# Fill slabs spread two to one between key units and recurrence units in a hybrid decoder layer

**Trace summary.** How to read it: one execution, slowest core, us unless ns; L and a number is a source line. 1 busy time by engine, 2 the same in 40 slices (tenths; PEclk the granted TensorE clock), 3 DMA queues, 4 the chain that set the end, 5 groups by cost and what they waited for, 6 DMA issues and landing times.

```text
span 497.5 us, 6698 instructions; the slowest of 8 cores (486.9 to 497.5 us)
## 1 busy us (share of the span) xinstructions
PE 468.7 (94%) x2233; PEld 273.4 (55%) x2233; DVE 187.2 (38%) x221; ACT 180.5 (36%) x228; POOL 53.6 (11%) x81
## 2 busy tenths in 40 slices
PE   5997999999899999999999999989999999999774
PEld 5675465665456555555655578625888863333110
DVE  2866737754776353235112602563111011011102
ACT  4753255566567618123115212372332110001100
POOL 1126621223122202000000000000000000000000
PEclk9999899999999999999999999999999999999999
DMA  7999499998978899999999999889999869999994
GB/s 200 323 258 348 161 307 328 304 282 275 308 239 283 267 320 262 321 339 342 309 323 344 341 303 293 297 259 332 342 324 337 296 186 290 338 351 310 338 336 189
DMA packets 42384, 148.14 MB, mean 298 GB/s; under 512 B 4848, under 2 KB 6256, under 8 KB 42352
## 3 DMA queue, kind: packets, MB, share of 16 engines
q1 hardware_dynamic: 41344, 146.88, 90.5%
q10 hardware_dynamic: 1008, 0.84, 0.7%
HBM read 147.18 MB, written 0.52 MB: 297 GB/s over the span
## 4 chain that ended last, share of the span: by engine, by line
PE 75%; DMA 9%; DVE 5%; issue 3%; SPq 3%; ACT 3%; POOL 2%; DVEq 0%; ACTq 0%; POOLq 0%
PE bank L819 31%; PE bank L809 9%; PE bank L810 9%; PE bank L811 9%; DMA stage<-w_slabs 5%; DMA ring_stages<-w_slabs 3%; PE bank L831 3%; PE bank L844 3%; PE bank L832 3%; PE bank L833 3%; SPq L703 2%; PE bank L859 1%; POOL k_area L757 1%; PE bank L941 1%; DVE rows_area L1321 1%
## 5 line engine op out<-in xcount | busy, mean ns | idle before, releaser
L809 PE MATMUL bank<-act,w_hl 128*128 128x512 f32 x256 | 104.4, 408 | 4.6 <-DVE w_hl L1165 2.5
L810 PE MATMUL bank<-act,w_hl 128*128 128x512 f32 x256 | 100.5, 392 | 0.0
L811 PE MATMUL bank<-act,w_hl 128*128 128x512 f32 x256 | 100.3, 392 | 0.0
L819 PE MATMUL bank<-stage,x_own 128*64 128x512 f32 x392 | 89.4, 597 | 0.0
L809 PEld LDWEIGHTS bank<-act,w_hl 128*128 128x128 f32 x256 | 48.3, 189 | 33.6 <-issue 24.4
L1150 DVE TENSOR_TENSOR w_hl<-stage,w_hl 128x1024 fp32r<-128x1024 f32 x28 | 34.7, 1239 | 75.5 <-ACT w_hl L997 75.3
L997 ACT CAST w_hl<-stage 128x1024 fp32r<-128x1024 f32 x28 | 29.2, 1044 | 86.1 <-DMA stage<-w_slabs 65.9
L819 PEld LDWEIGHTS bank<-stage,x_own 128*64 128x64 f32 x392 | 26.4, 136 | 51.6 <-issue 51.6
L811 PEld LDWEIGHTS bank<-act,w_hl 128*128 128x128 f32 x256 | 48.5, 189 | 10.5
L810 PEld LDWEIGHTS bank<-act,w_hl 128*128 128x128 f32 x256 | 48.5, 189 | 9.6 <-issue 0.5
L1138 ACT ACTIVATE px<-bank,cols 128x512 f32<-128x512 f32 x16 | 11.0, 688 | 43.9 <-PE bank L833 43.9
(11 more groups left out here) (228 smaller groups left out, 547.1 us busy)
## 6 DMA issues: line engine op xcount, KB each, us to landing
stage<-w_slabs SPq DMA_DIRECT2D x163, 512.0 KB, 9.3
lru_stages<-w_slabs SPq DMA_DIRECT2D x34, 512.0 KB, 13.8
late_stages<-w_slabs SPq DMA_DIRECT2D x21, 512.0 KB, 17.5
ring_stages<-w_slabs SPq DMA_DIRECT2D x11, 512.0 KB, 16.8
probs_stages<-w_slabs SPq DMA_DIRECT2D x8, 512.0 KB, 14.2
stage<-xT SPq DMA_DIRECT2D x7, 512.0 KB, 14.9
heads_stage<-w_slabs SPq DMA_DIRECT2D x6, 512.0 KB, 14.3
late_stages<-x_rows SPq DMA_DIRECT2D x5, 512.0 KB, 10.5
```

The lines of the kernel that those rows point to most:

```text
L809: pe.matmul(dst, hi, act[:, k, 0, :], start=k == 0, stop=False)
L810: pe.matmul(dst, hi, act[:, k, 1, :], start=False, stop=False)
L811: mm = pe.matmul(dst, lo, act[:, k, 0, :], start=False, stop=k == KC - 1)
L819: mm = pe.matmul(dst[a * OWN:(a + 1) * OWN, :], own, slab[:, a * SEQ:(a + 1) * SEQ], start=k == 0, stop=last)
```

**Starting point.**

| | before |
|---|---|
| median of 3 runs | 498.79 us (498.58 to 499.82) |
| profiled execution, its own time | 499.02 us |
| its span, slowest core | 497.5 us (cores 486.9 to 497.5) |
| TensorE matmul busy | 468.7 us, 94% |
| VectorE / ScalarE / GpSimd busy | 187.2 / 180.5 / 53.6 us |
| moved by DMA | 148.14 MB, mean 298 GB/s |
| line 819, x_own (fill) | x392, 89.4 us |
| lines 809, 810, 811 (units) | x256 each, 104.4, 100.5, 100.3 us |

**Computes.**

```
h = rms_norm(x);  q, k, v, g_attn, xr, g_lru, m_attn, m_lru = split(h @ w_in)
ya = block_attention(norm(q), norm(k), v) * silu(g_attn)      # 8 heads of 128
xr = causal_conv(xr)
yb = rg_lru(xr, gates) * silu(g_lru)                          # recurrence over the rows
merged = sigmoid(m_attn) * (ya @ w_up_attn) + sigmoid(m_lru) * (yb @ w_up_lru)
x = x + merged @ w_out
x = x + (p @ w_ple) * sigmoid(rms_norm(x) @ w_ple_gate + b)
```

**Change tried.** Of the fill slabs, 8 come ahead of unit 3. The next 103 are spread over the 20 halves of units 3 to 12, of which 3 to 7 are recurrence units and 8 to 12 key units. Before, every half was followed by the same number. Now a half of a key unit has twice the share of a half of a recurrence unit; the last three units, and everything behind them, are planned as before.

```diff
@@ make_plan
     fill(FIRST_FILL)
+    shares = [1 if UNITS[unit[1]][0] == "xr" else 2 for unit in units]
     for i, unit in enumerate(units):
         slabs.append(unit)
-        fill(FIRST_FILL + (early - FIRST_FILL) * (i + 1) // len(units))
+        fill(FIRST_FILL + int((early - FIRST_FILL) * sum(shares[:i + 1]) / sum(shares) + 0.5))
     slabs += [("unit", last + u, s) for s in range(2) for u in range(JOINT)]
     fill(taken + FILL_SLABS)
```

**Outcome.** The edit cost 1.7% of the run time.

The kernel got slower: 507.71 us (median of 4 runs, 505.24 to 509.3) against 499.31 us (498.58 to 500.76), a ratio of 1.0169 with a 95% interval of 1.0134 to 1.0205. The forecast was 499.6 us, with a range up to 504.0.

The account below looks back on a forecast made before the run. TensorE was taken as the bound around the change, transfers in the tail from about 410 us. A sum of about +0.3 us plus 0.5 us for small stalls gave 499.6 us, range 495.5 to 504.0.

Parts of the forecast that it names:

- a recurrence half would be bound by TensorE and a key half by transfers: Units 3 to 12: recurrence half 8.7 us of TensorE against 6.9 us of transfers; key half 11.8 against 12.3 us.
- y_own would come at 194 us: End of the recurrence: at 15 to 16 us a head, y_own moves only from 201.34 to about 194 us.
- the transfers would be about 6 slabs or 9 us short by then: Until about 194 us: only 12 slots exist, so transfers run at TensorE's pace and about 6 slabs fewer are in.
- this shortage would be given back after 385 us: Slices 31 to 33: the 9 us of missing transfers are given back in some 8.7 us of unused transfer time.
- the key halves draw 0.5 us more than comes in, 5 us in all, which the 12 slots hold: Ten key halves: each needs 12.3 us of transfers in 11.8 us of TensorE; the stock in the slots covers it.
- 0.5 us added for stalls: Whole kernel: an allowance of 0.5 us for small stalls, on top of a sum of about +0.3 us.
- The slack I counted on at 385 us: Slices 31 to 33: transfers at 296, 186 and 290 GB/s where 335 is usual, some 8.7 us unused.

**Why the prediction was wrong.**

**The cause of the 8.4 us.** ScalarE and VectorE work in a fixed order. That order has the split (cast and subtraction) of the first attention slab ahead of a key copy that TensorE's scores wait for. Uneven fill left the transfers about 6 slabs behind, the slab landed 13.67 us after its issue instead of 5.6, and TensorE waited 6.3 us at the scores, 0.3 us before. Two runs show the two halves of this. With the split of the first two attention slabs moved behind the key copies, and the transfers as late as ever, the loss of 7.8 us in the mean span of the cores at a granted clock of 0.97 or more, on one chip, became -0.4 us (the same move in the kernel before: +0.1 us). With the order untouched and six transfers in the key stretch cut to a sixteenth, the mean span was 0.7 us under that of the kernel before, within the uncertainty of the two means (1.5 and 1.3 us), and the same cut in the kernel before brought nothing (+0.4 us).

**The rest of the sum.** The last units began 1.9 us early, so the wait of 6.3 us put the first scores behind them 4.4 us late. The next 4.1 us were lost up to the first use of the attention slab, and TensorE at 1.2 in place of 2.4 GHz accounts for them. Right after the gap, the two groups of four matmuls took 1.97 and 1.71 us in place of 1.01 and 0.86, and the granted clock from 310 to 320 us was 0.81: 1.8 us. The first matmuls of the unit behind them took another 0.9 us more (the first of them 0.73 us in place of 0.43). At 336 us eight fill matmuls and four transposes took 3.06 and 1.05 us in place of 1.94 and 0.59, at a granted clock of 0.84 from 330 to 340 us: 1.6 us. The Trainium skill, in "TensorE: Matmul & The Clock Gate", section "What's actually happening", says that a gate halves the array's clock when it has recently been idle; the trace agrees for the first two, since these matmuls follow the wait of 6.3 us. The slow stretch at 336 us follows a wait of 2.08 us for ScalarE that the kernel before has too, and there the clock stays at 1.00; five of the eight cores of after show it, and why is open.

**What the prediction had right.** It said that a recurrence half would be bound by TensorE and a key half by transfers. From 112 to 162 us TensorE was busy 49.85 of 50 us with the DMA engines at 0.66, and from 212 to 312 us the DMA engines were at 1.00, 334 GB/s. It said that y_own would come at 194 us (193.03), and that the transfers would be about 6 slabs or 9 us short by then. The rate from 112 to 162 us fell from 279 to 218 GB/s, 5.8 slabs. It also said that this shortage would be given back after 385 us, where transfers wait for TensorE anyway. With the split moved, the slabs still came late and the span was that of before; there, on core 1, the transfers ran at 308 GB/s from 385 to 422.5 us, where the kernel before has 261, so 1.8 MB or 3.4 slabs came back at that place, and 2.2 slabs between 312.5 and 385 us already (328 against 312 GB/s).

**The step that failed** is the one between: "the key halves draw 0.5 us more than comes in, 5 us in all, which the 12 slots hold", with only 0.5 us added for stalls. It counted slabs in stock and asked whether TensorE would run out of fill. It did not run out: its waits for fill slabs on core 0 add up to 7.7 us, and to 7.9 us before. But a stock that is nearly used up also means that a slab lands long after its issue, and I never asked which instruction stands behind the first one to wait for such a slab. The trace of the kernel before had the answer: its cast at 309.19 us was already ended by a DMA, 4.57 us idle, with the key copy directly behind it, so there was no slack at that place for any delay. The slack I counted on at 385 us lay 75 us behind it. The Trainium skill, in "Perfetto Trace Analysis", section "Sequencer Loop", describes each engine's sequencer as reading the next instruction, which then waits for its semaphores. The trace agrees: ScalarE idled 12.74 us at the cast while the key copy's input had been ready since 307.85 us.

**The size of that term.** The forecast had 0.5 us for stalls; moving the split took 8.3 us away. How it grows with the shortage is open. With shares of 1 to 1.4 in place of 1 to 2, half as uneven, the ratio was still 1.0116 (1.0080 to 1.0152) against 1.0169, and in that trace another key copy, at 265 us, stood behind the cast of another late slab.

**What to carry to other kernels.**

When a change thins out transfers early, a full buffer later is not enough: list the instructions that wait for each late load, and what stands behind each of them in the same engine's order. An "idle <- DMA" of a few us in the kernel before, directly ahead of a step of the critical chain, is a place with no slack. In a list-scheduled kernel, look whether work on a prefetched tile can stand behind the latency-critical step of its engine when TensorE needs the tile much later, some 35 us here: the move cost the kernel before nothing (+0.1 us) and took the whole loss from the kernel after. Look at every engine of the split: with the cast of the first slab moved on ScalarE alone, about half of the loss stayed (ratio 1.0092), and VectorE idled 11.02 us at the subtraction ahead of the next key copy.

**What the hardware showed that I had not expected.**

The time from issue to landing moved with the backlog of the transfers: the first of these 512 KB loads was in 5.6 us after issue with the DMA engines busy 0.88 of the time (300 to 310 us, before), and 13.67 us with them busy throughout (after). It went by the queue more than by the size of the load: in the run with six transfers cut short, the loads of 32 KB issued between 215 and 260 us took 13.3 and 14.6 us on core 5 (medians for two groups of slots), and those of 512 KB beside them 14.8 to 17.3 us. The gap of 6.3 us cost more than itself, as eight matmuls behind it ran at half the clock, 1.8 us more for them, and the first ones of the next unit, 0.9 us more.
